# Chunk query projections in a bank of the scores, constants as bits on ScalarE's queue, and another order of the first loads

## The diff under test

Five things are altered. `merge` puts an `extra` unit out at once, also between `f2` beats, and takes it off the hold. `tables` counts running `f2` sums, and a projection that falls among them takes a bank of ring S. The bf16 constants are packed as bits by the host and loaded first on ScalarE's queue rather than converted on GpSimd's. The rows of block 1 wait for the first `fk` slab and the bias layout `RT` for the `fv` slab, and the first four normed tiles have a buffer each. In the last phase three `f2` units stand ahead of the merge.

```diff
@@ -23,6 +23,7 @@
 
 
 def host_consts():
+
     c = np.zeros((128, 896), np.float32)
     i = np.arange(128)
     tri = (i[:, None] <= i[None, :])
@@ -33,7 +34,8 @@
     c[:, 512:640] = 1.0
     c[:, 640:768] = 1.0 - ((i[:, None] < 64) & (i[None, :] >= 64))
     c[:, 768:896] = 1.0 - ((i[:, None] >= 64) & (i[None, :] < 64))
-    return c
+    half = (c[:, 256:896].view(np.uint32) >> 16).astype(np.uint16)
+    return np.concatenate([c[:, 0:256], np.ascontiguousarray(half).view(np.float32)], axis=1)
 
 
 def rel_layout(rel):
@@ -181,28 +183,22 @@
 
 def merge(slots, beats):
 
-
-    out, extra = [], []
+    out = []
     rate = len(slots) / sum(w for w, _ in beats)
     due, hold, at = 1.0, 0, 0
     for w, units in beats:
         while due >= 1.0 and hold <= 0 and at < len(slots):
-            out += slots[at][0]
-            hold = slots[at][1]
-            extra += slots[at][2]
+            own, hold, extra = slots[at]
+            out += own + extra
+            hold -= len(extra)
             at += 1
             due -= 1.0
-            if extra and units[-1][0] not in ("f2", "fo"):
-                out += extra
-                hold -= len(extra)
-                extra = []
         out += units
         hold -= 1
         due += rate * w
-    for units, _, more in slots[at:]:
-        out += units + extra + more
-        extra = []
-    return out + extra
+    for units, _, extra in slots[at:]:
+        out += units + extra
+    return out
 
 
 def projections(J):
@@ -235,7 +231,8 @@
     rest = [(1.0, units) for units in later]
     for w, units in front_beats(I):
         rest.append((0.5 if units[-1][0] == "op" else 1.5 if w == 1.4 else 0.6, units))
-    seq += [("phase", "last")] + merge([(units, 0, []) for _, units in f2_beats(I - 1)], rest) + [("fo", I - 1, 3)]
+    sums = [(units, 0, []) for _, units in f2_beats(I - 1)]
+    seq += [("phase", "last")] + [u for units, _, _ in sums[:3] for u in units] + merge(sums[3:], rest) + [("fo", I - 1, 3)]
     for _, units in f1_beats(I) + f2_beats(I):
         seq += units
     return seq + [("fo", I, 3)]
@@ -246,6 +243,7 @@
     n, top = {}, {}
     bank, bank_before, used, last_done = {}, {}, [-1] * 8, [None] * 8
     phase = "first"
+    sums = 0
     tmp, tmp_before, tmps = {}, {}, {}
     slabs, slab_at, slab_end = [], {}, {}
     xn_no = {}
@@ -294,7 +292,7 @@
             both = k in ("kk", "vv") or (k == "pj" and u[2] in ("fq", "fk", "fv"))
             ev[u] = "ac_ev" if both and len(ev) % 2 == 0 else "dv_ev"
             signal(ev[u], u)
-            sits(u, (ev[u], u))
+            sits(u, (ev[u], u), "S" if sums else "L")
             if k != "pj" or u[2] != "cq" or u[1] == 0:
                 key = {"kk": ("k", u[1] // 4), "vv": ("v", u[-1]), "pj": ("in", u[1], u[2] if k == "pj" else 0), "q": ("q", u[1], u[-1] // 4 if k == "q" else 0)}[k]
                 slab(key, ("pe_pj", u))
@@ -369,6 +367,7 @@
             _, I, half, kg, t = u
             signal("pe_f2", u[1:])
             slab(("f2", I, half, kg), ("pe_f2", u[1:]))
+            sums += (kg == 0) - (kg == 3)
             if kg == 0:
                 sits(("f2", I, half, t), ("dv_fg", (I, half, t)), "F")
             if kg == 3:
@@ -453,7 +452,7 @@
     w_ff2_d = din("w_ff2", [4 * D, D])
     g_ff_pre_d = din("g_ff_pre", [D])
     g_ff_post_d = din("g_ff_post", [D])
-    consts_d = din("consts", [128, 896])
+    consts_d = din("consts", [128, 576])
     out_d = nc.dram_tensor("out", [S_TOK, D], F32, kind="ExternalOutput").ap()
 
     es = ExitStack()
@@ -518,7 +517,8 @@
         return slots_of(u[1], 12 + 2 * tmp_of[u], 2).bitcast(F32)
 
     def xnp(site, I, t):
-        return slots_of(0 if site == "mix" else I, 20 + 2 * (T["xn_no"][site, I, t] % 2), 2)
+        no = T["xn_no"][site, I, t]
+        return slots_of(0 if site == "mix" else I, (16 if no in (2, 3) else 20) + 2 * (no % 2), 2)
 
     def arena_f32(slot, cnt):
         return arena[:, slot:slot + cnt, :].rearrange("p a b -> p (a b)").bitcast(F32)
@@ -824,7 +824,7 @@
                 act.wait_ge(d[f"mem{t}"], 16)
             else:
                 act.wait_ge(s["dv_po"], n["dv_po", (I, "mix" if site == "mem" else "mem", t)])
-            if no >= 2:
+            if no >= 4:
                 before = [x for x in T["xn_no"] if T["xn_no"][x] == no - 2][0]
                 act.wait_ge(s["pe_tr"], n["pe_tr", before])
             c, l, r = [xn_col(no, i) for i in range(3)]
@@ -966,6 +966,7 @@
             settle()
             eng.activation(out=post_col("ff", t, 4), in_=post_col("ff", t, 3), func=AF.Exp, scale=-0.5).then_inc(s["ac_fr"], 1)
 
+        eng.dma_start(out=cbf[:].bitcast(F32), in_=consts_d[:, 256:576]).then_inc(d["cbf"], 16)
         gcol_load(eng, "mix", g_mix_pre_d, 8)
         eng.dma_start(out=bfbc[:], in_=bcast_row(b_fgt_d, 8)).then_inc(d["bf"], 16)
         eng.dma_start(out=cf32[:], in_=consts_d[:, 0:256]).then_inc(d["cf"], 16)
@@ -1214,7 +1215,6 @@
 
     def pool_program(eng):
         pool = Once(eng)
-        eng.dma_start(out=cbf[:], in_=consts_d[:, 256:896]).then_inc(d["cbf"], 16)
         eng.dma_start(out=wfg[:], in_=w_in_v[:, :, 1536:1544]).then_inc(d["wfg"], 16)
         for key, end in T["loads"]:
             if end is not None:
@@ -1243,10 +1243,13 @@
 
         for t in range(4):
             eng.dma_start(out=xfirst[t], in_=x_d[t * 128:(t + 1) * 128, :]).then_inc(d[f"xf{t}"], 16)
+
+        sp.wait_ge(*slab_sem(("in", 0, "fk")))
         for t in range(2):
             load_xs(1, t)
         eng.dma_start(out=cch[:], in_=bass.AP(tensor=rel_d.tensor, offset=256, ap=[[0, 128], [257, 8]]),
                       allow_slow_non_contiguous=True).then_inc(d["cch"], 16)
+        sp.wait_ge(*slab_sem(("in", 0, "fv")))
         eng.dma_start(out=RT, in_=relt_d).then_inc(d["RT"], 16)
         gcol_load(eng, "fox", g_fox_d, 4)
         gcol_load(eng, "chk", g_chk_d, 4)
```

## The computation

```python
h = rmsnorm(x, g_mix_pre)
proj = h @ w_in                    # fq fk fv (512 each), f_logit (8), cq ck cv (512 each)
y_fox = forgetting_attention(fq, fk, fv, f_logit)  # 8 heads of 64, causal, bias from summed log gates
y_chk = chunked_relpos_attention(cq, ck, cv, rel_bias)  # 8 heads, own chunk of 64 + 8 before
y = concat(rmsnorm(y_fox, g_fox_out), rmsnorm(y_chk, g_chk_out))
x = x + rmsnorm(y @ w_out, g_mix_post)
h = rmsnorm(x, g_mem_pre)
x = x + rmsnorm(cross_attention(h, rmsnorm(mem, g_mem_kv)), g_mem_post)   # 256 memory tokens, 4 heads of 256
h = rmsnorm(x, g_ff_pre)
y = square(relu(h @ w_ff1)) @ w_ff2          # hidden 4096
x = x + rmsnorm(y, g_ff_post)
```

## Baseline

| | before |
|---|---|
| time, median of 3 runs | 1291.49 us (1290.59 to 1292.61) |
| profiled execution, its time | 1291.76 us |
| span of its slowest core (8 cores: 1279.9 to 1290.2) | 1290.2 us |
| TensorE matmul busy | 1100.4 us (85%) |
| ScalarE busy | 649.3 us (50%) |
| VectorE busy | 578.5 us (45%) |
| chain that ended last | PE 67%, ACT 10%, issue 8%, DVE 7%, DMA 6% |
| software DMA queue | 121.82 MB, 65.9% of 16 engines |

### Its profile

How to read it: one execution, slowest core, us unless ns; L and a number is a source line. 1 busy time by engine, 2 the same in 40 slices (tenths; PEclk the granted TensorE clock), 3 DMA queues, 4 the chain that set the end, 5 groups by cost and what they waited for, 6 DMA issues and landing times.

```text
span 1290.2 us, 18729 instructions; the slowest of 8 cores (1279.9 to 1290.2 us)
## 1 busy us (share of the span) xinstructions
PE 1100.4 (85%) x5445; PEld 522.0 (40%) x5552; DVE 578.5 (45%) x1158; ACT 649.3 (50%) x1416; POOL 111.3 (9%) x131
## 2 busy tenths in 40 slices
PE   1967798978889995896799999489969879998996
PEld 1434444434444442443344444134334434443442
DVE  4365547475552114736554300436465536265302
ACT  2346645776662542666566355346766734243301
POOL 1001011100000100000000100001000011111100
PEclk9989899989998997999799999789999999999998
DMA  9986798555557777972657866938376699979991
GB/s 187 147 183 93 139 160 131 76 90 90 88 83 106 107 116 144 201 113 26 113 92 122 129 100 99 208 53 142 47 147 97 101 140 151 168 99 186 160 155 68
DMA packets 146897, 156.75 MB, mean 121 GB/s; under 512 B 22768, under 2 KB 138736, under 8 KB 146672
## 3 DMA queue, kind: packets, MB, share of 16 engines
q0 software_dynamic: 131184, 121.82, 65.9%
q1 hardware_dynamic: 14288, 33.58, 8.1%
q10 hardware_dynamic: 1328, 0.14, 0.1%
HBM read 268.96 MB, written 8.39 MB: 215 GB/s over the span
## 4 chain that ended last, share of the span: by engine, by line
PE 67%; ACT 10%; issue 8%; DVE 7%; DMA 6%; ACTq 0%; DVEq 0%; POOL 0%; POOLq 0%
PE bank L621 66%; DMA wcq<-w_in 3%; DMA wsl<-w_in 2%; ACT pt L886 2%; ACT arena L831 2%; DMA cv<-w_out 1%; PE bank L631 1%; ACT rd L894 1%; ACT rd L893 1%; DVE xres L1162 1%; ACT rd L896 1%; DVE pt L1118 1%; ACT junk L917 1%; DVE y L1130 1%; DVE y L1129 1%
## 5 line engine op out<-in xcount | busy, mean ns | idle before, releaser
L621 PE MATMUL bank<-actT,wsl 128*128 128x512 bf16 (+1 forms) x1468 | 352.2, 387 | 14.9 <-DMA wsl<-w_in 6.8
L886 ACT ACTIVATE pt<-bank,biasI 128x512 bf16<-128x512 f32 (+3 forms) x288 | 166.4, 629 | 162.3 <-PE bank L621 160.9
L621 PEld LDWEIGHTS bank<-actT,wsl 128*128 128x128 bf16 x1504 | 148.4, 101 | 179.8 <-issue 31.5
L621 PE MATMUL bank<-wsl,arena 128*128 128x512 bf16 x753 | 175.7, 379 | 0.8
L621 PE MATMUL bank<-wsl,actT 128*128 128x512 bf16 x608 | 146.8, 386 | 2.5 <-DVE cv L1066 1.3
L1178 DVE TENSOR_TENSOR arena<-f32p 128x512 bf16<-128x512 f32 x128 | 87.6, 690 | 114.8 <-ACT f32p L950 114.7
L950 ACT ACTIVATE f32p<-bank 128x512 f32<-128x512 f32 x128 | 75.5, 597 | 103.5 <-PE bank L621 102.2
L621 PEld LDWEIGHTS bank<-wsl,arena 128*128 128x128 bf16 x768 | 74.9, 98 | 88.2
L886 ACT ACTIVATE pt<-bank,cch 128x512 bf16<-128x512 f32 (+1 forms) x192 | 90.3, 523 | 19.9 <-PE bank L621 19.9
L621 PE MATMUL bank<-pt,fv 128*128 128x512 bf16 (+3 forms) x283 | 79.6, 354 | 19.1 <-DVE pt L1118 12.9
L621 PEld LDWEIGHTS bank<-wsl,actT 128*128 128x128 bf16 x624 | 61.2, 100 | 72.2 <-issue 7.0
(11 more groups left out here) (155 smaller groups left out, 1266.6 us busy)
## 6 DMA issues: line engine op xcount, KB each, us to landing
wsl<-w_ff POOLq DMA_DIRECT2D x50, 1024.0 KB, 9.4
wsl<-w_in POOLq DMA_DIRECT2D x19, 1024.0 KB, 8.7
arena<-x SPq DMA_DIRECT2D x16, 512.0 KB, 8.7
wsl<-w_mq POOLq DMA_DIRECT2D x7, 1024.0 KB, 13.4
xres<-x SPq DMA_DIRECT2D x12, 512.0 KB, 10.1
wsl<-w_out POOLq DMA_DIRECT2D x6, 1024.0 KB, 11.8
wsl<-w_mo POOLq DMA_DIRECT2D x6, 1024.0 KB, 9.5
out<-xres SPq DMA_DIRECT2D x12, 512.0 KB, 7.1
```

What stands on the lines that cost most here:

```text
L621: inst = eng.matmul(out, lhsT=l, rhs=r, start=(first and i == 0), stop=(last and i == len(pairs) - 1))
L886: eng.activation(out=pt_of(u)[:, n0:n1], in_=bank_of(u)[:, n0:n1], func=AF.Exp, bias=bias, scale=1.0).then_inc(s["ac_ex"], 1)
```

## Expected

TensorE, busy for 85% of the span, was taken to set the end in the middle of the kernel. The terms -32 + 3 - 6 - 3 + 3 = -35 us gave 1256.5 us, range 1244 to 1271 us.

## On the chip

The edit saved 0.74% of the run time.

The kernel with the change took 1282.8 us (median of 6 runs, 1280.31 to 1286.57) against 1292.15 us (6 runs) for the kernel before: a ratio of 0.9926, 95% interval 0.9905 to 0.9947. That is 9.4 us saved where 35 were forecast, and the time lies above the range. In this document a time is the median of all runs of a kernel, while a ratio compares fast runs alone (now and then one die runs at a lower clock and the whole execution takes longer), so a ratio is not the quotient of two medians.

The account below looks back on a forecast made before the run.

Parts of the forecast that it names:

- the two waits for the chunk query weights would go: Blocks 2 and 3: chunk query projections emitted at once stand a dozen slots apart, so both weight-tile waits go: minus 32 us.
- the bank of the scores would cost 3 us: Four chunk query projections take a bank whose exponential has just begun; waits of 0.6 us each, estimated plus 3 us.
- the start would give 6 us: Start: first projection's slab may land 8 us earlier, but DMA engines stay full until about 75 us: minus 6 us.
- three MLP sums ahead of the last phase would give 3 us: End: three MLP sums ahead of the output projection can cover the 4.7 us wait for its slab: minus 3 us.
- a busier TensorE would lose 3 us of clock: Whole kernel: TensorE without its rests may be granted a little less clock: plus 3 us.
- the rival for slower: Blocks 2 and 3: each of 112 forgetting-attention pairs waits 0.63 us more, 70 us against 38 gained, 1323 us; slower: chance 0.03.

## Review

### Why the prediction was wrong

The change was forecast to save 35 us and saved 9.4. The main cause is the price of the new order together with the borrowed bank of the scores: 20 us, where the forecast had put 3. The figures below that are called a mean are those of the mean core of a profiled execution, between marks that every kernel has: the starts of the normalisations of its attention groups (a group is a pair of heads). Two stretches carry most of it, the first two of the forgetting attention's groups in block 2 and the same in block 3, where the kernel before had its waits of 12 and 20 us. By these marks the mean core's change of -10.7 us (1284.4 to 1273.7 us) is -32.7 for the waits, +20 for order and bank, +2.8 up to block 2, +1.3 between and behind the two stretches, and -2.1 at the end.

**That the two waits for the chunk query weights would go, for 32 us: right.** Both are absent after the change. With the second weights in a tile of their own, and order and banks untouched, the kernel was 31 us faster (ratio 0.9757), and the two stretches with the waits became 11.2 and 21.5 us shorter. So the waits were worth what the forecast put on them, 32.7 us.

**That the bank of the scores would cost 3 us: this step failed, and it is the main cause.** With the new order and bank the same two stretches gave +4.9 and -17.6 us instead of -11.2 and -21.5: the price was 16 us in block 2 and 4 us in block 3, 20 us in all. The times of whole executions say the same: timed beside one kernel, the new order and bank alone came to a ratio of 0.9902 (0.9866 to 0.9938), the tile of its own with the old order to 0.9757 (0.9722 to 0.9792), which is 19 us apart. In block 2, on core 0 of the changed kernel:

- TensorE waited 2.65 and 4.24 us for the exponentials that free the bank. The forecast took 0.6 us a case from the mean of old waits, on the ground that the bank's exponential has just begun. It had not: behind the scores that ended at 488.8 us it began at 492.25 us. The projection is emitted at a change of head pair, where ScalarE first works off the old pair's normalisation (three steps of 0.6 us) and sometimes the norm of an MLP row.
- After those waits the granted clock was lower (0.50 in the 4.5 us from 492 us on), and the four groups of eight matmuls behind them took 3.03, 2.47, 3.57 and 2.90 us where 1.89 is normal, 4.4 us in sum.
- The second slab of `w_out` was waited for: 7.3 us on core 0, between 1.8 and 11.2 us on the eight cores, 7.0 on their mean. The eight matmuls behind it took 3.57 us, 1.7 more than normal.

These are 20.3 us. Against them stand waits of 1.8, 0.7 and 0.5 us that the kernel with the tile of its own had there, which leaves 17.3; core 0's difference between the two kernels in this stretch is 18.2 us (+4.9 against -13.3). In block 3 only one projection took such a bank, so three did in all and not the forecast's four. On the slowest core it waited 2.23 us, and the sixteen matmuls behind the wait took 1.7 us more than normal, together 4.0 us.

That the price is the order's and the bank's, and neither the start's nor a debt of the DMA queue, was shown by three runs. The new order and bank alone, with the old start, cost +3.7 us in block 2. With the same wait removed by the second tile, no core waited for `w_out` there. Moving each projection one MLP sum back took 11 us off the changed kernel (0.9841 against 0.9926); the first projection of block 2 then had a bank outside the scores and no wait. Order and bank were not changed one without the other, so how the 20 us divide between them is open.

On the clock, the Trainium skill (TensorE: Matmul & The Clock Gate, "What's actually happening") says that "the default state is throttled, and activity releases the throttle". The trace agrees in this: 1.00 in the 8.5 us before the wait of 4.24 us, 0.50 in the 4.5 us from 492 us on, and the full speed again from 500.03 us on.

**The slab of `w_out` was a new wait, which the forecast did not look for: it had no term for it.** It is loaded into the buffer of the last MLP slab of the sums. In the old order two projections stood between the last of these sums and the product that needs the new slab, along with any wait for their weights. In the new order they stand ahead, and one sum more has slid back. On core 4 the load was issued 18.7 us before it was needed with the tile of its own (486.2 to 504.9 us) and landed in 12.8; with the change it was issued about 12.4 us before (506.8 to 519.2 us) and landed in 18.6. So the lead fell below the landing time. The shorter lead alone would have cost 0.4 us there (12.8 less 12.4); the rest of that core's wait of 6.4 us is the longer landing, and what made it longer wasn't tried.

**That the start would give 6 us: the first half right, the sum wrong.** The first projection did begin earlier, by 5.6 us on the mean core and 7.6 on the slowest, and the mean core was 5.2 us ahead at the first normalisation. At the second it was 2.7 us behind. The rows of block 1 had been put behind the weight slabs; on core 0 the last two were asked for from 54.8 us on, the first of them landed 18.6 us later, and ScalarE, whose next exponentials stand behind them in its queue, waited 8.9 us (7.5 to 11.1 on the eight cores):

```profile
61.73 0.59 ACT L893 ACTIVATE rd<-bank 64x512 f32<-64x512 f32 x1
...
73.51 1.06 ACT L831 ACTIVATE arena<-arena 128x1024 bf16<-128x1024 f32 x1 [8.93 <-DMA arena<-x]
```

The forecast had seen that the DMA engines were full until 75 us, and took only 2 us off for it. It did not look at what else was put off with the rows: three loads of gain columns, 4 bytes a packet, which now stood ahead of the rows while the slabs kept the engines busy. With these loads issued first the rows landed in 7.6 to 9.6 us and the wait for them was gone on every core, but the first slabs came later instead, and the lead at the first normalisation was 0.5 us and no longer 5.2. Without the two waits of the row queue there was no wait for the rows and no lead either: the first normalisation came 0.8 us later than in the kernel before. At the second normalisation the kernels with the changed start were 1.3 to 2.7 us behind, and these two 1.1; but two kernels whose start is as before were 0.9 and 1.0 behind as well, so what is left is 2 us at most and not shown. With the start's changes alone the ratio was 1.0006 (0.9988 to 1.0025), which leaves no room for 6 us. So where there was an early lead it was lost by the second normalisation, and the two runs that took the wait for the rows away had hardly any lead.

**That three MLP sums ahead of the last phase would give 3 us: about right, but not by the wait named.** The stretch from the last normalisation to the end was 2.1, 2.5, 3.2 and 3.2 us shorter on the mean core in the four kernels that had them, and within 0.9 us of before in the three others. The wait for `w_out` in that phase stayed, 4.2 us against 4.7. What gave the 2 to 3 us wasn't isolated.

**That a busier TensorE would lose 3 us of clock: nothing to see.** The forecast had no row for this term. The granted clock of the median core of a die was 0.955 before and 0.954 and 0.955 after. With the waits removed by the second tile alone it was 0.962 and 0.963: it rose where the rests went.

**That the score pairs would fall out of step (the rival for slower): did not happen.** Outside the moved projections no wait for an exponential was longer than 0.91 us on the slowest core.

### What to carry to other kernels

A wait for one buffered load has two cures: another buffer, or another order. Here a tile of 2 KB a partition that lay idle just then gave 31 us, and the reordering with a borrowed bank 9 to 13. Before a unit is moved onto a resource that another engine frees, read what stands in that engine's queue at just that place in the order, not the mean of its waits; and count the lead of every load that hangs on the units which the move pushes back. When a queue is made to wait, everything behind that wait moves too; list it, small packets first, and look who needs each piece where it lands.

### What the runs showed of the hardware

A queue of tiny packets beside a queue of large ones went forward one packet for one: 544 packets of 4 bytes against 545 of 1 KB in 4 us, on core 0 of the kernel after. So a few kilobytes of gain columns held up what stood behind them: 512 KB of block 1's rows landed 18.6 us after their issue, against 7.9 us in the kernel before and 8.3 us with the gain columns issued ahead of everything that waits. The Trainium skill (DMA: Bandwidth & Descriptors, "Queues, rings and completion order") says that each engine takes turns between its queues packet by packet; the equal counts agree with that.

Short waits of TensorE were followed by a lower clock, and not by their length alone. A wait of 4.24 us had a granted clock of 0.50 behind it, and one of 2.65 us had 0.65 in the 4 us from 449.5 us on. A shorter one still slowed the matmuls, on core 4 of the kernel after:

```profile
788.12 2.55 PE L621 MATMUL bank<-actT,wcq 128*128 128x512 bf16 x8 [2.23 <-ACT pt L886]
790.47 2.96 PE L621 MATMUL bank<-wsl,arena 128*128 128x512 bf16 x8
```

while a wait of 2.45 us, in the run with the projections moved one MLP sum back, left its eight matmuls at 1.89 us.
